# Near values from unsplit fp32 products instead of three split ones, in a two-layer encoder on eight cores

## The edit

The near values' slab is no longer split. Its tile multiplies the unsplit near tokens `hwin` by the raw slab, once instead of three times. The wait for the tokens' low parts goes to the first quarter's key tiles, and the slots at which the two slabs still split are copied are named anew, in the last quarter at slots 1 and 3 instead of 1, 3 and 7.

```diff
-SPLIT_SLABS = (("V", 0), ("K", 1), ("K", 2))
+SPLIT_SLABS = (("K", 1), ("K", 2))
...
-SPLIT_AHEAD = ((1, 3, 6),) * (QUARTERS - 1) + ((1, 3, 7),)
-HIGHS_AT = {NT * q + slot: [SPLITS[3 * q + i]] for q in range(QUARTERS) for i, slot in enumerate(SPLIT_AHEAD[q])}
+SPLIT_AHEAD = ((3, 6),) * (QUARTERS - 1) + ((1, 3),)
+HIGHS_AT = {NT * q + slot: [SPLITS[2 * q + i]] for q in range(QUARTERS) for i, slot in enumerate(SPLIT_AHEAD[q])}
...
                 elif what == "V":
                     for a in (0, 1):
                         for k in range(KT):
-                            if q == 0:
-                                pe.wait_ge(hlo_dve, k + 1)
                             w = slice(k * QF, k * QF + QF)
                             t = slice(a * CHUNK0, a * CHUNK0 + CHUNK0)
-                            last = three(ps[0:CHUNK0, bank, a * QF:a * QF + QF], hh[:, k, t], hl[:, k, t], hi(n, w),
-                                         lo(n, w), k == 0, k == KT - 1)
+                            last = nc.tensor.matmul(ps[0:CHUNK0, bank, a * QF:a * QF + QF], hwin[:, k, t], raw(n, w),
+                                                    start=(k == 0), stop=(k == KT - 1))
                 else:
                     for k in range(KT):
                         w = slice(k * QF + part * P, k * QF + part * P + P)
                         if g:
+                            if j < NT:
+                                pe.wait_ge(hlo_dve, k + 1)
                             last = three(ps[:, bank, :], hi(n, w), lo(n, w), hh[:, k, :], hl[:, k, :],
                                          k == 0, k == KT - 1)
```

## The computation

```python
def dilated_mixture_mixer(h, w_qkv, w_o, pos):
    qkv = (h @ w_qkv).reshape(B, S, N_GROUPS, 3, N_HEADS, HEAD_DIM)
    for g, (window, dil) in enumerate(((128, 1), (512, 4), (2048, 16))):
        q = rope_partial(qkv[:, :, g, 0], pos)
        k = rope_partial(qkv[:, :, g, 1], pos)
        o, lse = dilated_attention(q, k, qkv[:, :, g, 2], dil, window // (2 * dil))
        ...
    wts = jax.nn.softmax(jnp.stack(lses, axis=0), axis=0)
    o = jnp.einsum('gbsh,gbshd->bshd', wts, jnp.stack(outs, axis=0))
    return o.reshape(B, S, D_MODEL) @ w_o
# layer: h = modulate(rms_norm(x)); x = x + g1*mixer(h); h = modulate(rms_norm(x)); x = x + g2*swiglu_ffn(h)
```

## Where the time went without the edit

| | before |
|---|---|
| median of 3 runs | 623.15 us (622.42 to 623.82) |
| profiled execution: its time / its span | 624.16 us / 622.4 us |
| span of the eight cores | 614.4 to 622.4 us |
| PE busy / VectorE busy / ScalarE busy | 87% / 66% / 38% |
| DMA traffic of the span | 182.97 MB, mean 294 GB/s |
| chain that ended last: PE / VectorE / DMA / ScalarE | 69% / 12% / 10% / 5% |

### One profiled run, no edit

One profiled execution on the slowest core, in us unless ns is written; L12 is line 12 of the kernel. 1 busy time (PEld: TensorE's weight loads), 2 busy tenths in 40 slices (PEclk: granted clock), 3 DMA queues, 4 the chain that ended last, 5 costly groups with the idle time before them and its releaser, 6 DMA issues.

```text
span 622.4 us, 10184 instructions; the slowest of 8 cores (614.4 to 622.4 us)
## 1 busy us (share of the span) xinstructions
PE 539.6 (87%) x4192; PEld 451.6 (73%) x4192; DVE 411.7 (66%) x650; ACT 233.8 (38%) x381; POOL 0.2 (0%) x4
## 2 busy tenths in 40 slices
PE   2329999999979999899997988999999999699763
PEld 1129988878868888787986988999856997466310
DVE  0896799987857887598931157889896895322103
ACT  3252140423023220421225366666794751333201
POOL 0000000000000000000000000000000000000000
PEclk9855899999988999799998688999999899799998
DMA  8999999998879976999797065999999999999991
GB/s 220 343 331 326 331 325 269 329 315 276 271 236 331 333 251 231 314 325 325 242 320 290 1 236 193 329 317 345 338 345 337 332 331 344 338 339 342 327 361 69
DMA packets 33479, 182.97 MB, mean 294 GB/s; under 512 B 4184, under 2 KB 4440, under 8 KB 17818
## 3 DMA queue, kind: packets, MB, share of 16 engines
q1 hardware_dynamic: 33434, 182.33, 88.3%
HBM read 182.05 MB, written 0.26 MB: 293 GB/s over the span
## 4 chain that ended last, share of the span: by engine, by line
PE 69%; DVE 12%; DMA 10%; ACT 5%; issue 2%; SPq 1%; DVEq 0%; ACTq 0%
PE ps L1198 12%; PE ps L1200 12%; PE ps L1199 12%; PE ps L1170 8%; PE ps L1295 8%; DMA ada_ring<-adaw 5%; PE ps L1186 5%; DMA w_raw<-wstream 5%; PE ps L1220 5%; PE ps L1238 3%; DVE ada_ring L859 2%; DVE w_lo L851 2%; ACT w_hi L621 2%; DVE w_raw L859 2%; PE ps L1158 1%
## 5 line engine op out<-in xcount | busy, mean ns | idle before, releaser
L859 DVE CUSTOM_DVE_ANT_0 ada_ring<-ada_ring,cond,ada_bias 128x1024 f32<-128x1024 f32 x88 | 109.9, 1282 | 39.5 <-DMA ada_ring<-adaw 38.9
L851 DVE TENSOR_TENSOR w_lo<-w_raw,w_hi 128x2048 fp32r<-128x2048 f32 x30 | 68.6, 2290 | 44.5 <-ACT w_hi L621 44.3
L1220 PE MATMUL ps<-h_near,w_raw 128*128 128x68 f32 x384 | 57.2, 318 | 21.2 <-DMA w_raw<-wstream 16.4
L1220 PEld LDWEIGHTS ps<-h_near,w_raw 128*128 128x128 f32 x384 | 55.0, 231 | 25.7 <-issue 19.8
L621 ACT CAST w_hi<-w_raw 128x2048 fp32r<-128x2048 f32 x30 | 57.1, 1906 | 14.4 <-DMA w_raw<-wstream 13.5
L1198 PE MATMUL ps<-w_hi,act_parts 128*66 128x256 f32 x184 | 53.3, 290 | 4.5 <-DVE act_parts L944 2.6
L1199 PE MATMUL ps<-w_hi,act_parts 128*66 128x256 f32 x184 | 52.8, 287 | 0.0
L1170 PE MATMUL ps<-probs_t,h_by_token 128*128 128x136 f32 (+1 forms) x320 | 50.4, 311 | 2.5 <-ACT probs_t_near L665 0.7
L1198 PE MATMUL ps<-h_hi,w_hi 128*128 128x512 f32 x128 | 51.5, 402 | 0.5 <-DVE rope_b L914 0.5
L1170 PEld LDWEIGHTS ps<-probs_t,h_by_token 128*128 128x128 f32 x320 | 46.0, 218 | 7.3 <-issue 5.3
L682 ACT COPY mixed<-ps 128x272 f32<-128x272 f32 (+1 forms) x80 | 27.3, 341 | 63.2 <-PE ps L1170 61.5
(11 more groups left out here) (144 smaller groups left out, 959.5 us busy)
## 6 DMA issues: line engine op xcount, KB each, us to landing
w_raw<-wstream SPq DMA_DIRECT2D x77, 1024.0 KB, 11.1
w_raw_more<-wstream SPq DMA_DIRECT2D x45, 1024.0 KB, 14.2
ada_ring<-adaw SPq DMA_DIRECT2D x88, 512.0 KB, 9.2
w_raw<-adaw SPq DMA_DIRECT2D x8, 512.0 KB, 18.5
x_all<-xT SPq DMA_DIRECT2D x4, 512.0 KB, 10.1
cond<-cb SPq DMA_DIRECT2D x1, 512.0 KB, 3.8
x_own<-xown SPq DMA_DIRECT2D x1, 264.0 KB
cos<-rope SPq DMA_DIRECT2D x1, 256.0 KB
```

The lines of the kernel that those rows point to most:

```text
L851: nc.vector.tensor_tensor(lo(n, ALL), raw(n, ALL), hi(n, ALL).bitcast(F32), ALU.subtract).then_inc(lo_ready, 1)
L859: nc.vector.tensor_tensor_reduce(ada(c), ada(c), cond[:, :], 1.0, bias[:, m:m + 1], ALU.mult, ALU.add, modv[:, m:m + 1]).then_inc(mod_read ...
L1220: last = nc.tensor.matmul(ps[:, bank, i * TQ:i * TQ + TQ], raw(n, w), hwin[:, k, OWNED], start=(k == 0), stop=(k == KT - 1))
```

## Measured

Change in run time: +0.83%.

The kernel got slower: the ratio to the kernel before is 1.0083 (95% interval 1.0053 to 1.0113), 5.2 us more on 623.49 us (3.3 to 7.0), the median of the kernel before with a fourth run. The median is 628.79 us. Some executions of either kernel were disturbed, with one die at a lower clock; medians hold them and the ratios don't, so differences are read from the ratios here.

What follows compares the result with a forecast made beforehand. TensorE was taken to bound the stage from about 55 to 345 us. Four longer value tiles, 4.9 us, less 1.8 us for the freed ScalarE copy, gave 3.1 us slower: 626.2 us, range 622.6 to 628.8 us.

Steps and rivals of the forecast that it cites:

- TensorE is the short engine in this stage: From about 55 to 345 us TensorE waits only some 15 us; the stopped weight stream carries loss or gain to the end.
- A new tile: Each near-value tile: 32 records of 256 columns at 216 ns, 6.9 us, 1.2 us more than the old tile.
- Four tiles, 4.9 us: The four rewritten value tiles, one per quarter, together cost TensorE 4.9 us more.
- The freed ScalarE copy: Quarter 1, between exponentials and transposes: without the value slab's copy, TensorE's longest wait, 3.3 us, shrinks by 1.8 us.
- The two waits on the normalised probabilities: Before the transposes of the probabilities: 4.8 us of waits on VectorE's multiplication hang on late modulation weights and stay.
- The moved wait for the tokens' low parts: At the first quarter's key tiles: costs nothing, since the low parts are done by the first key tile.
- The way to end not slower: Attention stage: freed 2.3 us subtractions also remove all 4.8 us of waits, giving 621.5 us; chance of faster by over 0.2% 0.15.

Runs made afterwards that it cites:

- freed engines alone: Full change, but value tiles again 48 split products of the tokens' own parts, slab neither copied nor subtracted; ratio 1.0011 to the kernel before (0.9997 to 1.0024).

## Afterwards

### Why the direction was right, and which term was wrong

The main cause: the four near-value tiles take TensorE longer in unsplit fp32 than in three split products, and TensorE sets the end of the attention stage, behind which the weight stream starts again. With the new products alone, and the copies and subtractions of the slab kept, the kernel took 1.0076 times the time of before (1.0053 to 1.0099); the full change took 1.0083 (1.0053 to 1.0113); and with split products and the slab's copies and subtractions left out it took 1.0011 (0.9997 to 1.0024). The clock is not the cause: on core 5 the granted clock from 55 to 345 us was 0.94 before and 0.95 after. Nor are late modulation chunks: in single profiled executions the four cores that hardly wait for these chunks took 615.7 us in the mean before, 619.1 after, 618.1 with the new products alone and 614.6 with the freed engines alone.

The forecast was 3.1 us more, 626.2 us, and 5.2 us more were measured. The median of 628.79 us stands at the very top of the stated range (622.6 to 628.8), so the terms below that were wrong nearly carried it out.

- *TensorE is the short engine in this stage, and the weight stream carries a delay to the end.* Right. The weight stream still stops until the last values are done, with a DMA share of 0.00 from 350 to 365 us, and then needs 261 us, against 262 before.
- *A new tile takes 32 records of 216 ns, 6.9 us, 1.2 us more than before, read from the near key tile at 0.845 ns a column.* Right: 6.95 us and 217 ns where the clock is full (PEclk 1.00 from 121 to 128 us), which is 0.848 ns a column again; the weight loads stay hidden. An unsplit product of 256 columns takes 434 ns in its two records, and three split products take 3 x 118 = 354 ns. The Trainium skill ("FP8 and Floating Point Precision", section "TensorE Precision Notes") gives true fp32 four passes through the array. The trace comes near that, with 434 ns against 118 ns for one split product, 3.7 to 1.
- *Four tiles, 4.9 us.* A little small. On core 5 the four took 7.0, 5.7, 5.7 and 5.7 us before and 8.6, 7.0, 7.0 and 6.9 us after (each to the start of the copy of its values), 5.4 us more. The first one begins while the granted clock is at its lower level (0.50 from 46 to 65 us), so that its longer form costs 1.6 us and not 1.2.
- *The freed ScalarE copy shortens TensorE's longest wait, 3.3 us, in quarter 1, by 1.8 us.* Wrong, and this is the step that failed: the forecast of +3.1 us stood for 4.9 less these 1.8, and 5.2 were measured. The longest wait was not in quarter 1; the wait there was 0.76 us before and 0.75 us after. The total and the longest of a wait were read from one table and the place from another, a line in the chain of waits.

The timeline of the kernel before shows the place (start us, us, engine, line, what; in brackets the idle time before it and what ended it). First ScalarE and TensorE in quarter 1:

```profile
110.73 1.88 ACT L621 CAST w_hi<-w_raw 128x2048 fp32r<-128x2048 f32 x1
...
111.99 0.60 PE L1158 MATMUL ps<-ident,probs 128*128 128x128 f32 x4
...
112.63 0.28 ACT L664 COPY probs_t<-ps 128x136 f32<-128x136 f32 x1
...
113.35 0.63 PE L1158 MATMUL ps<-ident,probs 128*128 128x128 f32 x4 [0.76 <-ACT probs_t_near L665]
```

The slab's copy runs from 110.73 to 112.61 us. The transposes that ScalarE must read next run from 111.99 to 112.59 us, after TensorE has come to them in its own order. The copy filled time in which ScalarE would have waited, and the wait behind it is 0.76 us. In the kernel after (core 7), ScalarE waits 1.81 us there, and TensorE waits as long as before:

```profile
113.93 0.60 PE L1158 MATMUL ps<-ident,probs 128*128 128x128 f32 x4
114.57 0.28 ACT L664 COPY probs_t<-ps 128x136 f32<-128x136 f32 x1 [1.81 <-PE ps L1158]
...
115.29 0.63 PE L1158 MATMUL ps<-ident,probs 128*128 128x128 f32 x4 [0.75 <-ACT probs_t_near L665]
```

The longest wait of the kernel before was here, behind the attention's last tile, where the change does nothing:

```profile
332.00 0.60 PE L1158 MATMUL ps<-ident,probs 128*128 128x128 f32 x4
...
332.37 1.90 ACT L621 CAST w_hi<-w_raw 128x2048 fp32r<-128x2048 f32 x1
334.17 1.07 ACT L696 COPY gates_by_token<-ps 66x512 f32<-66x512 f32 x2
...
335.12 0.28 ACT L664 COPY probs_t<-ps 128x136 f32<-128x136 f32 x1
...
335.86 0.63 PE L1158 MATMUL ps<-ident,probs 128*128 128x128 f32 x4 [3.25 <-ACT probs_t_near L665]
```

Here a copy of a slab's high part does hold TensorE back, but it is a slab of the output projection: with two copies of gates behind it, it kept ScalarE from the transposes for 2.5 us after they were done (332.60 to 335.12 us). To move it was not tried.

The line L621 of quarter 1 was in the chain because the chain goes back over the releaser that came last, and over what that engine did before; an engine's line there does not say that TensorE would come earlier without it.

- *The two waits on the normalised probabilities (VectorE's multiplication before the transposes) hang on late modulation chunks and stay.* Nearly right. On the four cores that have both they went from 4.8 to 6.4 us before to 3.2 to 5.1 us after, 1.4 us less in the mean; that is too little to be read from the time, whose interval runs from 3.3 to 7.0 us more. That the longer tiles let late chunks land under TensorE's work is an explanation and not shown by itself. With the products alone, and VectorE's work kept, these waits were 2.9 to 4.3 us, and with the freed engines alone 3.5 to 4.7 us, so the runs do not tell the two parts apart on this point.
- *The moved wait for the tokens' low parts costs nothing.* Right: it has no row among TensorE's waits after.
- *The way to end not slower, the whole 4.8 us of waits gone with the freed subtractions.* Refuted: with those left out and the old tile times these waits were still 3.5 to 4.7 us, and the kernel was 0.7 us above before (0.2 below to 1.5 above).

### What to carry to other kernels

Trading a three-way split for unsplit fp32 products saves the copies and subtractions and charges TensorE more for the same columns, 434 against 354 ns for 256 columns here; in this stage, where TensorE is busy nearly throughout, that was a loss. Before a wait is credited to a freed instruction, find the wait itself in the timeline, with the releaser and its start, and check whether the releaser's engine would otherwise have stood idle: here 1.9 us of ScalarE work in the chain was worth nothing that could be measured. A gain from shortening a tile is not the mirror of the loss from lengthening it: with half of the products of each value tile left out, the tiles took some 14 us less and the kernel 10.1 us less than after the change, and part of the rest turned into other waits.

### What the runs showed of the hardware

The cores of one execution fall into two kinds, in the kernel before and after. On four of them modulation chunks come late twice; the others hardly wait. The difference is larger than the change itself, some 6 us between their means before. In the kernel before, the chain of core 5 (622.4 us) runs through such a chunk to the transposes (start us, length us, what), and this wait comes to 4.8 us there in two places:

```profile
172.19 9.16 DMA ada_ring<-adaw
181.37 1.28 DVE ada_ring L859
182.78 0.47 DVE probs L934
183.29 1.13 PE ps L1158 x4
```

Core 7 (614.4 us) has it once (total us, times, longest us):

```profile
PE ps L1158 <- DVE probs L934: 0.8, 1, 0.8
```

And the granted clock differs with it. The stretch from 225 to 265 us (busy PE, PEld, DVE, ACT, POOL; PEclk, DMA share, GB/s) first on core 5 and then on core 7:

```profile
225.00:265.00 40.00, 37.20 (x399) 32.31 (x398) 28.93 (x65) 8.14 (x18) 0.00 (x0) 0.91 0.83 265
```

```profile
225.00:265.00 40.00, 38.47 (x416) 33.74 (x416) 30.74 (x67) 9.33 (x22) 0.00 (x0) 1.00 0.90 294
```

Core 5 waited 2.0 us for the late chunk near 255 us:

```profile
256.00 1.11 PE L1158 MATMUL ps<-ident,probs 128*128 128x128 f32 x4 [2.04 <-DVE probs L934]
```

From 256 to 265 us its granted clock was 0.69, on core 7 it was 1.00. So the work behind the wait ran at the lower level in part: four transposes took 1.1 us, against 0.63 us where the clock is full, and the wait cost more than its length. In the kernel before the late cores are 0, 2, 5 and 6, in the kernel after 0, 2, 5 and 7, and each time they are the slowest four: 620.3 to 622.4 us against 614.4 to 617.4 us for the others before, and 624.0 to 627.3 us against 618.6 to 619.6 us after. They are not any four cores: in all five profiles of this case the cores with both waits are one of each pair 0 and 1, 2 and 3, 4 and 5, 6 and 7. In 15 of 17 further executions of the kernel before, the four slowest cores were one of each pair too. Why one core of a pair is late, and which one it is, was not tried.
